# Hybrid attention, state-space and expert layer: the expert loops written out, and two unsplit weight slabs per expert instead of three

## The chip, the core and the metric

The kernel runs on one core of one Trainium2 chip. The core has TensorE for matrix products, VectorE (DVE in the profile), ScalarE (ACT), GpSimd (POOL), SyncE (SP), which here issues the weight transfers, and 16 DMA engines. The metric is the device time of one execution in microseconds (us); lower is better.

## What is computed

One decoder layer for 256 tokens of width 1024 in float32. A first part (attention and a Mamba-2 mixer) is untouched by the change. The second part is a mixture of experts: each token goes to 4 of 32 experts.

```python
def moe_ffn(h, w_router, b_router, w_gate_up, b_gate_up, w_down, b_down):
    ...
    def expert_block(args):
        xblk, e = args
        gu = jnp.matmul(xblk, w_gate_up[e]) + b_gate_up[e]
        g = jnp.minimum(gu[:, 0::2], SWIGLU_LIMIT)
        u = jnp.clip(gu[:, 1::2], -SWIGLU_LIMIT, SWIGLU_LIMIT)
        act = (u + 1.0) * (g * jax.nn.sigmoid(SWIGLU_ALPHA * g))
        return jnp.matmul(act, w_down[e]) + b_down[e]
```

For each expert `w_gate_up[e]` is 1024 x 2048 and `w_down[e]` is 1024 x 1024. Their 12 MB are read once.

## The kernel before

**Slabs.** The weights of an expert come in 12 slabs of 1 MB (256 rows by 1024 columns): slabs 0 to 3 are the first half of the columns of `w_gate_up`, 4 to 7 the second half, 8 to 11 are `w_down`. SP issues one transfer for each (line 493), in the order `LOADS`, into six slots: raw 0 to 3, a part of `work`, and `gate_s`. A slot is filled again when its slab has been read; SP waits for that, and the waits stand in one queue.

**Split and unsplit.** Products must keep nearly float32 accuracy. A split slab is taken apart: ScalarE rounds it to a high part (`hi_part`, line 1376, tiles `w_hi` or `deep_hi`), VectorE subtracts that from the slab and so makes the low part (`lo_part`, line 1902, tiles `w_lo` or `deep_lo`), and TensorE multiplies with both at its fast float32r rate (line 1003). Four ring buffers hold the parts. For slab 6 (`POOLED`) GpSimd makes the low part (line 623). An unsplit slab (`NATIVES`) is multiplied as plain float32 out of its slot (line 998): nothing for ScalarE and VectorE, more time on TensorE. Before, slabs 0, 4 and 8 are unsplit.

**One expert on TensorE.** Slabs 0 to 3; the transposes of the one-hot matrix (1037, 1040); slabs 4, 5; `turn_act(0)`; slab 6; a gather for a later expert (954); slab 7; another gather; slabs 8, 9; `turn_act(1)` (1029), which transposes the second half of the activation; `combine` (974), which adds the previous expert's result to the output; slabs 10, 11. After slab 3 and after slab 7 a half of the hidden layer is complete: ScalarE copies one part of each sum over (`half`, 1386), VectorE adds it (`summing`, 1907) and forms the activation: `clamps` (1913, 1914), a sigmoid on ScalarE (1391), `swiglu` (1918, 1920). TensorE turns it, ScalarE and VectorE split the turned block (`at_hi_part` 1399, `at_lo_part` 1926; tile `actT`). Slabs 8 and 9 need the first half of `actT`, slabs 10 and 11 the second, that is `at_lo_part(1)`.

**Order and loops.** Each engine's order inside an expert is written out by hand, in the functions `expert` of the engines, and waits are on semaphore counts. An engine does its instructions in their order. TensorE, SP and GpSimd run a loop of 4 rounds over a body of 8 experts (`Fori`, `TURNED` = 8); ScalarE and VectorE have experts 0 to 7 written out, a loop of 2 rounds for experts 8 to 23, and experts 24 to 31 written out. In the loops the counts to wait for are computed in registers.

## Time and profile before

| | us |
|---|---|
| median of 3 runs | 1556.65 (1554.06 to 1558.92) |
| the profiled execution | 1554.14 |
| its span in the trace | 1552.3 |
| first TensorE product of expert 0 | 473.1 |
| last TensorE product of expert 31 ends | about 1540.7 |

| engine | busy us | share of the span |
|---|---|---|
| TensorE products | 1481.4 | 95% |
| VectorE | 1200.6 | 77% |
| ScalarE | 1025.0 | 66% |
| GpSimd | 199.4 | 13% |

The busy share is a mean over both parts of the layer. The 32 experts take 1067 us of the span, and the change touches them alone. An expert takes nearly 33 us, so one microsecond in each is 32 us of the total. A busy TensorE only says that its queue had a product in it. The views that decide are the chain of waits and the timelines of the engines within one expert.

### The profile page before, as it was taken

The page shows a single profiled execution, that of the slowest core. Times are in us where ns is not written, and L with a number is a line of the kernel's source. Part 1 is how long each engine was busy: PE and PEld are TensorE (multiplying, and loading weights), DVE is VectorE, ACT ScalarE, POOL GpSimd, SP SyncE. Part 2 cuts the span into 40 slices and gives each one's busy share as a digit, 9 for nine tenths or more (in the row PEclk, how much of TensorE's full clock was granted, in tenths as well). Part 3 has the DMA queues.
Part 4 walks back from the last instruction along what each step waited for, and adds up shares of the span by engine and source line. Part 5 has one row for each costly group of instructions (what it writes and reads, how often), then busy time and mean ns, then how long its engine had stood idle before and what let it go on. Part 6 is the DMA issues. An engine that isn't in the chain of part 4 may idle for free.

```text
span 1552.3 us, 19463 instructions
## 1 busy us (share of the span) xinstructions
PE 1481.4 (95%) x6733; PEld 1078.5 (69%) x6733; DVE 1200.6 (77%) x1242; ACT 1025.0 (66%) x1067; POOL 199.4 (13%) x101
## 2 busy tenths in 40 slices
PE   4999999999969999999999999989999989999997
PEld 3877799888746676666676666656666656666765
DVE  3766677777648888888788888778888878888886
ACT  3654565465427777777777777667777767777774
POOL 3000001211201111111111111111211111211111
PEclk9999999999969999999999999999999999999999
DMA  7543355343547999999999999989999999999994
GB/s 225 170 155 122 107 190 179 119 153 122 162 143 271 379 391 389 390 386 348 368 395 388 387 382 382 362 298 387 388 391 386 380 339 372 392 385 388 387 376 182
DMA packets 136389, 470.28 MB, mean 303 GB/s; under 512 B 7476, under 2 KB 7552, under 8 KB 136208
## 3 DMA queue, kind: packets, MB, share of 16 engines
q1 hardware_dynamic: 134720, 464.02, 80.6%
q0 software_dynamic: 1552, 4.78, 1.2%
q8 instruction: 63, 1.03, 0.3%
q14 instruction: 54, 0.44, 0.1%
HBM read 467.73 MB, written 1.05 MB: 302 GB/s over the span
## 4 chain that ended last, share of the span: by engine, by line
PE 74%; DMA 10%; DVE 7%; issue 4%; ACT 3%; POOL 1%; SPq 0%; DVEq 0%; ACTq 0%; POOLq 0%
PE pt L1003 24%; PE pt L998 16%; PE pu L645 15%; DMA gate_s<-in_w_gate_up 8%; PE pu L683 4%; DVE w_lo L1902 3%; PE pu L974 2%; PE pt L1016 2%; PE pb L954 2%; DMA raw<-in_w_gate_up 1%; DMA raw<-in_w_in 1%; PE pt L707 1%; DVE summed L1907 1%; DVE deep_lo L1902 1%; PE pb L1037 1%
## 5 line engine op out<-in xcount | busy, mean ns | idle before, releaser
L1902 DVE TENSOR_TENSOR w_lo<-raw,w_hi 128x2048 fp32r<-128x2048 f32 x144 | 327.8, 2285 | 72.2 <-ACT w_hi L1376 72.2
L1376 ACT ACTIVATE w_hi<-raw 128x2048 fp32r<-128x2048 f32 x144 | 273.5, 1910 | 55.7 <-DMA raw<-in_w_gate_up 35.5
L1003 PE MATMUL pt<-w_hi,part_b 128*128 128x512 f32 x576 | 246.9, 429 | 2.1 <-DVE w_lo L1902 2.1
L998 PE MATMUL pt<-raw,part_b 128*128 128x512 f32 x512 | 246.2, 604 | 0.0
L1003 PE MATMUL pt<-w_lo,part_b 128*128 128x512 f32 x576 | 225.4, 391 | 0.0
L623 POOL TENSOR_TENSOR w_lo<-gate_s,w_hi 128x2048 fp32r<-128x2048 f32 x24 | 113.1, 4711 | 717.7 <-ACT w_hi L1376 717.7
L1493 DVE TENSOR_TENSOR w_lo<-raw,w_hi 128x2048 fp32r<-128x2048 f32 x56 | 128.8, 2317 | 56.5 <-ACT w_hi L1122 56.5
L645 PE MATMUL pu<-w_hi,part_a 128*128 128x512 f32 x512 | 166.1, 397 | 1.9 <-DVE part_a L1511 1.9
L998 PEld LDWEIGHTS pt<-raw,part_b 128*128 128x128 f32 x512 | 98.9, 193 | 85.0 <-issue 79.4
L1907 DVE TENSOR_TENSOR summed<-pt,other_half 64x512 f32<-64x512 f32 x128 | 88.1, 688 | 66.7 <-ACT other_half L1386 66.0
L1003 PEld LDWEIGHTS pt<-w_hi,part_b 128*128 128x128 f32 x576 | 108.4, 188 | 34.0 <-issue 11.5
L1003 PEld LDWEIGHTS pt<-w_lo,part_b 128*128 128x128 f32 x576 | 108.4, 188 | 31.5 <-issue 11.5
L1122 ACT ACTIVATE w_hi<-raw 128x2048 fp32r<-128x2048 f32 x56 | 105.6, 1906 | 29.6 <-PE pu L645 21.7
L1902 DVE TENSOR_TENSOR deep_lo<-raw,deep_hi 128x2048 fp32r<-128x2048 f32 x48 | 109.7, 2285 | 18.2 <-ACT deep_hi L1376 18.2
L1003 PE MATMUL pt<-w_hi,actT 128*128 128x512 f32 x288 | 122.4, 425 | 0.0
L998 PE MATMUL pt<-work,actT 128*128 128x512 f32 x256 | 118.3, 604 | 3.4 <-DVE summed L1907 0.3
L1376 ACT ACTIVATE w_hi<-gate_s 128x2048 fp32r<-128x2048 f32 x48 | 91.9, 1914 | 38.6 <-DMA gate_s<-in_w_gate_up 28.4
L645 PEld LDWEIGHTS pu<-w_hi,part_a 128*128 128x128 f32 x512 | 96.1, 188 | 25.1 <-issue 3.4
L1003 PE MATMUL pt<-w_lo,actT 128*128 128x512 f32 x288 | 112.6, 391 | 0.0
L1376 ACT ACTIVATE deep_hi<-raw 128x2048 fp32r<-128x2048 f32 x48 | 91.7, 1909 | 12.3 <-DMA raw<-in_w_gate_up 8.9
L1016 PE MATMUL pt<-b_gu,b_sel 128*128 128x512 f32 x128 | 83.9, 656 | 16.6 <-issue 9.8
L645 PE MATMUL pu<-w_lo,part_a 128*128 128x512 f32 x256 | 99.6, 389 | 0.0
(300 smaller groups left out, 2655.1 us busy)
## 6 DMA issues: line engine op xcount, KB each, us to landing
raw<-in_w_gate_up SPq DMA_DIRECT2D x192, 1024.0 KB, 9.8
raw<-in_w_down SPq DMA_DIRECT2D x64, 1024.0 KB, 10.7
raw<-in_w_in SPq DMA_DIRECT2D x40, 1024.0 KB, 5.1
work<-in_w_gate_up SPq DMA_DIRECT2D x32, 1024.0 KB, 9.6
gate_s<-in_w_gate_up SPq DMA_DIRECT2D x32, 1024.0 KB, 11.3
work<-in_w_down SPq DMA_DIRECT2D x32, 1024.0 KB, 11.2
gate_s<-in_w_down SPq DMA_DIRECT2D x32, 1024.0 KB, 8.5
raw<-in_w_o_ssd SPq DMA_DIRECT2D x8, 1024.0 KB, 5.3
```

Source lines behind the costliest of these rows:

```text
L623: pool.tensor_tensor(ring_lo[q], slots[slot_of(POOLED)], ring_hi[q], ALU.subtract).then_inc(pooled_lo, 1)
L645: last_mm = pe.matmul(dst, stat_parts[a], move_parts[b], start=first and q == 0, stop=last and q == 2)
L683: mm = pe.matmul(dst, (w_hi, w_lo)[a][:, (g + s) % RING, kk, P * t:P * (t + 1)], hT[b][:, k, :], start=k == 0 and q == 0 and t % 2 == 0, s ...
L954: mm = pe.matmul(dst[:, GROUP * ROWS * part:GROUP * ROWS * (part + 1)], h2s[part][:, t, P * c:P * (c + 1)], p_tr[:, buf, t, :, :].rearrang ...
L998: mm = pe.matmul(pt[:, b, :], operand[:, k, :].bitcast(F32), in_rows[slot_of(s)][:, kk, N * b:N * (b + 1)], start=opens, stop=last and kk ...
L1003: mm = pe.matmul(pt[:, b, :], operand[:, k, :], ring[q].rearrange("p a n -> p (a n)")[:, cols], start=opens and part == 0, stop=last and k ...
L1016: pe.matmul(pt[:, b, :], b_sel[:, :], b_gu[:, D * u + N * b:D * u + N * (b + 1)], start=True, stop=False)
L1122: act.activation(w_hi[:, g % RING, :, :], raw[:, g % RAW, :, :], ACT.Copy).then_inc(hi_ready, 1)
L1376: act.activation(ring_hi[ring_of(to, s)], slots[slot_of(s)], ACT.Copy).then_inc(hi_ready, 1)
L1493: dve.tensor_tensor(w_lo[:, g % RING, :, :], raw[:, g % RAW, :, :], w_hi[:, g % RING, :, :], ALU.subtract).then_inc(lo_ready, 1)
L1902: dve.tensor_tensor(ring_lo[q], slots[slot_of(s)], ring_hi[q], ALU.subtract).then_inc(lo_ready, 1)
L1907: dve.tensor_tensor(summed[at, :], pt[at, b, :], other_half[at, :], ALU.add).then_inc(sum_read, 1)
```

## The change

Three things, all in the experts' part:

1. The loops over experts are gone on all five engines. 32 experts are written out, and waits are on constants.
2. `NATIVES` is (0, 4): slab 8 is split like the others. `LOADS` and `ROW_BLOCKS` follow: the `w_down` slabs come in the order 8, 9, 10, 11, so slab 8 lands in raw 2 and 10 in `work`.
3. ScalarE and VectorE make one more part per expert, and their order changes. ScalarE: `sigmoid(0)` ahead of `hi_part(7)`, then 8 and `at_hi_part(0)`, 9; `hi_part(10)` after `gathered(1)`. VectorE: `lo_part(8)` behind `lo_part(7)`, and `lo_part(9)` between `summing(1, 1)` and `clamps(1)`.

```diff
-NATIVES = (0, 4, 8)
+NATIVES = (0, 4)
...
-ROW_BLOCKS = (1, 0, 2, 3)
-LOADS = (1, 2, 0, 3, 5, 6, 4, 7, 9, 10, 8, 11)
+ROW_BLOCKS = (1, 0, 2, 3, 1, 0, 2, 3, 0, 1, 2, 3)
+LOADS = (1, 2, 0, 3, 5, 6, 4, 7, 8, 9, 10, 11)
...
-            with sp.Fori(0, EXPERTS // TURNED) as i:
-                for j in range(TURNED):
-                    expert(i, j, i * TURNED + j)
+            for e in range(EXPERTS):
+                expert(*divmod(e, TURNED), e)
...
                 one_hot_turned()
+                sigmoid(0)
                 hi_part(j, 7)
-                sigmoid(0)
+                hi_part(j, 8)
+                at_hi_part(0)
                 hi_part(j, 9)
-                at_hi_part(0)
-                hi_part(j, 10)
                 gathered(0)
                 half(1, 0)
                 half(1, 1)
                 gathered(1)
+                hi_part(j, 10)
+                sigmoid(1)
                 hi_part(j, 11)
-                sigmoid(1)
                 at_hi_part(1)
...
                 lo_part(j, 7)
+                lo_part(j, 8)
                 at_lo_part(0)
-                lo_part(j, 9)
                 summing(1, 0)
                 summing(1, 1)
+                lo_part(j, 9)
                 clamps(1)
                 bias_select(i, j + 1).then_inc(bsel_ready, 1)
                 lo_part(j, 10)
```

The other engines' loops go in the same way as SP's.

VectorE in the middle of an expert, from the second part of `swiglu(0)` to `at_lo_part(1)`, before (a row with `w_lo` or `deep_lo` is one `lo_part`):

```order
L1920 SCALAR_TENSOR_TENSOR actv<-uc,sig 128x256 [waits glu_ready]
L1902 TENSOR_TENSOR w_lo<-raw,w_hi 128x2048 [waits hi_ready]
L1926 TENSOR_TENSOR actT<-pa,actT 128x4x64 [waits at_hi]
L1902 TENSOR_TENSOR w_lo<-raw,w_hi 128x2048 [waits hi_ready]
L1907 TENSOR_TENSOR summed<-pt,other_half 64x512 [waits half_ready] x2
L1913 TENSOR_SCALAR gm<-summed 128x256 [waits sum_read]
L1914 TENSOR_SCALAR uc<-summed 128x256
L1892 TENSOR_SCALAR b_sel<-ones,esel 64x64
L1902 TENSOR_TENSOR w_lo<-raw,w_hi 128x2048 [waits hi_ready]
L1918 TENSOR_TENSOR sig<-gm,sig 128x256 [waits sig_ready]
L1920 SCALAR_TENSOR_TENSOR actv<-uc,sig 128x256 [waits glu_ready]
L1902 TENSOR_TENSOR deep_lo<-gate_s,deep_hi 128x2048 [waits hi_ready]
```

The same stretch after the change:

```order
L1894 TENSOR_TENSOR deep_lo<-raw,deep_hi 128x2048 [waits hi_ready]
L1894 TENSOR_TENSOR w_lo<-raw,w_hi 128x2048 [waits hi_ready]
L1918 TENSOR_TENSOR actT<-pa,actT 128x4x64 [waits at_hi]
L1899 TENSOR_TENSOR summed<-pt,other_half 64x512 [waits half_ready] x2
L1894 TENSOR_TENSOR w_lo<-raw,w_hi 128x2048 [waits hi_ready]
L1905 TENSOR_SCALAR gm<-summed 128x256 [waits sum_read]
L1906 TENSOR_SCALAR uc<-summed 128x256
L1884 TENSOR_SCALAR b_sel<-ones,esel 64x64
L1894 TENSOR_TENSOR w_lo<-work,w_hi 128x2048 [waits hi_ready]
L1910 TENSOR_TENSOR sig<-gm,sig 128x256 [waits sig_ready]
L1912 SCALAR_TENSOR_TENSOR actv<-uc,sig 128x256 [waits glu_ready]
L1894 TENSOR_TENSOR deep_lo<-gate_s,deep_hi 128x2048 [waits hi_ready]
```

Two low parts stood between `summing(1, 1)` and `at_lo_part(1)`, which is the row behind the last one shown; now three stand there. Two stood, and still stand, between `swiglu(0)` and the sums.

TensorE from the end of the second gather into slab 8, before:

```order
L954 MATMUL pb<-p_tr,part_a 128x256 x3
L1020 REGISTER_ALU [waits at_lo]
L987 REGISTER_ALU [waits sum_read]
L998 MATMUL pt<-work,actT 128x512 [waits slot_in4]
L998 MATMUL pt<-work,actT 128x512
L1020 REGISTER_ALU
L998 MATMUL pt<-work,actT 128x512 [waits sum_read]
L998 MATMUL pt<-work,actT 128x512
L991 REGISTER_ALU
L1003 MATMUL pt<-w_hi,actT 128x512 [waits lo_ready]
```

and after:

```order
L952 MATMUL pb<-p_tr,part_a 128x256 x3
L1001 MATMUL pt<-w_hi,actT 128x512 [waits lo_ready,sum_read,at_lo]
L1001 MATMUL pt<-w_lo,actT 128x512
L1001 MATMUL pt<-w_hi,actT 128x512
L1001 MATMUL pt<-w_lo,actT 128x512
L1001 MATMUL pt<-w_hi,actT 128x512 [waits sum_read]
L1001 MATMUL pt<-w_lo,actT 128x512
L1001 MATMUL pt<-w_hi,actT 128x512
L1001 MATMUL pt<-w_lo,actT 128x512
L1001 MATMUL pt<-deep_hi,actT 128x512 [waits lo_ready]
```

Four float32 products have become eight float32r products, slab 9 follows with its own wait for its low part, and the register instructions are gone.

## Rows read from the trace of the kernel before

**Rows 1.** Chain that ended last, one expert's end: start us, us, what.
```profile
760.50 3.70 PE pt L998 x8
764.20 1.85 PE pt L1003 x8
...
766.27 1.85 PE pu L974 x8
768.12 3.67 PE pt L1003 x16
...
771.85 0.47 PE pt L1016
...
837.11 0.47 PE pt L1016
```
**Rows 2.** Timeline of GpSimd, once per expert: start us, us, instruction [idle before].
```profile
481.34 6.06 POOL L623 TENSOR_TENSOR w_lo<-gate_s,w_hi 128x2048 fp32r<-128x2048 f32 x1 [54.14 <-ACT w_hi L1376]
...
711.48 4.54 POOL L623 TENSOR_TENSOR deep_lo<-gate_s,deep_hi 128x2048 fp32r<-128x2048 f32 x1 [28.58 <-ACT deep_hi L1376]
747.30 5.29 POOL L623 TENSOR_TENSOR w_lo<-gate_s,w_hi 128x2048 fp32r<-128x2048 f32 x1 [31.27 <-ACT w_hi L1376]
...
978.26 4.54 POOL L623 TENSOR_TENSOR deep_lo<-gate_s,deep_hi 128x2048 fp32r<-128x2048 f32 x1 [28.68 <-ACT deep_hi L1376]
1018.47 6.02 POOL L623 TENSOR_TENSOR w_lo<-gate_s,w_hi 128x2048 fp32r<-128x2048 f32 x1 [35.68 <-ACT w_hi L1376]
...
1250.52 4.54 POOL L623 TENSOR_TENSOR deep_lo<-gate_s,deep_hi 128x2048 fp32r<-128x2048 f32 x1 [28.30 <-ACT deep_hi L1376]
1287.94 4.57 POOL L623 TENSOR_TENSOR w_lo<-gate_s,w_hi 128x2048 fp32r<-128x2048 f32 x1 [32.88 <-ACT w_hi L1376]
...
1517.15 4.55 POOL L623 TENSOR_TENSOR deep_lo<-gate_s,deep_hi 128x2048 fp32r<-128x2048 f32 x1 [28.13 <-ACT deep_hi L1376]
```
**Rows 3.** Windows in one expert, and after TensorE stood idle: us, busy by engine, clock, DMA share, GB/s.
```profile
912.00:932.00 20.00, 19.77 (x90) 13.63 (x90) 17.70 (x20) 14.37 (x17) 4.37 (x1) 1.00 1.02 403
902.00:907.00 5.00, 4.94 (x16) 2.46 (x15) 3.61 (x2) 4.87 (x5) 0.00 (x0) 1.00 0.95 261
...
1004.00:1007.00 3.00, 2.49 (x4) 1.30 (x5) 0.00 (x0) 0.00 (x0) 0.00 (x0) 0.63 1.02 380
```
**Rows 4.** Chain that ended last: one transfer in the experts' part.
```profile
898.05 11.61 DMA gate_s<-in_w_gate_up
```
**Rows 5.** Timeline of ScalarE at the loop's middle turn.
```profile
1011.83 1.92 ACT L1376 ACTIVATE w_hi<-raw 128x2048 fp32r<-128x2048 f32 x1 [9.34 <-issue]
```
**Rows 6.** Timeline of TensorE at the same turn.
```profile
1004.51 0.59 PE L1016 MATMUL pt<-b_gu,b_sel 128*128 128x512 f32 x1 [2.83 <-issue]
```
**Rows 7.** Chain that ended last: SP at the first turn.
```profile
717.06 5.55 issue
```
**Rows 8.** Timeline of VectorE at the end of the same expert as rows 1.
```profile
759.69 0.68 DVE L1907 TENSOR_TENSOR summed<-pt,other_half 64x512 f32<-64x512 f32 x1 [0.83 <-ACT other_half L1386]
760.59 0.69 DVE L1907 TENSOR_TENSOR summed<-pt,other_half 64x512 f32<-64x512 f32 x1 [0.22 <-ACT other_half L1386]
761.32 0.29 DVE L1913 TENSOR_SCALAR gm<-summed 128x256 f32<-128x256 f32 x1
...
761.90 2.28 DVE L1902 TENSOR_TENSOR deep_lo<-raw,deep_hi 128x2048 fp32r<-128x2048 f32 x1
764.10 0.41 DVE L1918 TENSOR_TENSOR sig<-gm,sig 128x256 f32<-128x256 f32 x1
...
764.88 2.29 DVE L1902 TENSOR_TENSOR w_lo<-gate_s,w_hi 128x2048 fp32r<-128x2048 f32 x1
767.20 0.42 DVE L1926 TENSOR_TENSOR actT<-pa,actT 128x256 fp32r<-128x256 f32 x1
```
**Rows 9.** The page's part on transfers: a slab that travels nearly alone.
```profile
raw<-in_w_o_ssd SPq DMA_DIRECT2D x8, 1024.0 KB, 5.3
```
**Rows 10.** Chain that ended last: four float32 records after TensorE's 2.83 us idle.
```profile
1005.10 3.31 PE pt L998 x4
```

More of the change, by code:

```diff
@@ L187, in expert_slab_source @@
         w, col = (w_gate_up, D * (s // 4)) if s < 8 else (w_down, 0)
-        at = 2 * P * ROW_BLOCKS[s % 4]
+        at = 2 * P * ROW_BLOCKS[s]
         rows = w[0, bass.ds(e, 1), at:at + 2 * P, col:col + D]
@@ L626, in _ @@
             pool.nop().then_inc(pooled_lo, 1)
-            with pool.Fori(0, EXPERTS // TURNED) as i:
-                for j in range(TURNED):
-                    low_part(i, j)
+            for e in range(EXPERTS):
+                low_part(*divmod(e, TURNED))
             pool.wait_ge(tables, 2)
@@ L993, in slab @@
                         for kk in range(2):
-                            k = 2 * ROW_BLOCKS[s % 4] + kk
+                            k = 2 * ROW_BLOCKS[s] + kk
                             cols = slice(D * kk + N * b, D * kk + N * (b + 1))
@@ L1091, in _ @@
             first_gather()
-            with pe.Fori(0, EXPERTS // TURNED) as i:
-                for j in range(TURNED):
-                    expert(i, j, 0)
+            for e in range(EXPERTS):
+                expert(*divmod(e, TURNED), 0)
             n_over = pe.value_load(over_i[0:1, 0:1], min_val=0, max_val=OVER // TURNED)
@@ L1460, in _ @@
                 act.activation(dst, src, ACT.Copy).then_inc(first_read[0], 1)
-            expert(0, 0, 0, True, True)
-            for j in range(1, TURNED):
-                expert(0, j, 0, False, True)
-            with act.Fori(1, EXPERTS // TURNED - 1) as i:
-                for j in range(TURNED):
-                    expert(i, j, 0, False, True)
-            for j in range(TURNED):
-                expert(EXPERTS // TURNED - 1, j, 0, False, j + 1 < TURNED)
+            for e in range(EXPERTS):
+                expert(*divmod(e, TURNED), 0, e == 0, e + 1 < EXPERTS)
             n_over = act.value_load(over_i[0:1, 0:1], min_val=0, max_val=OVER // TURNED)
@@ L1980, in _ @@
             dve.wait_ge(opened, 1)
-            expert(0, 0, 0, True, True)
-            for j in range(1, TURNED):
-                expert(0, j, 0, False, True)
-            with dve.Fori(1, EXPERTS // TURNED - 1) as i:
-                for j in range(TURNED):
-                    expert(i, j, 0, False, True)
-            for j in range(TURNED):
-                expert(EXPERTS // TURNED - 1, j, 0, False, j + 1 < TURNED)
+            for e in range(EXPERTS):
+                expert(*divmod(e, TURNED), 0, e == 0, e + 1 < EXPERTS)
             n_over = dve.value_load(over_i[0:1, 0:1], min_val=0, max_val=OVER // TURNED)
```

## The prediction

> **What bounds the kernel now.** Only the experts change, so I read the stretch from 473 us on. I began with the chain of waits. At the end of an expert it runs on TensorE without a gap: slab 8 takes 3.70 us, slab 9 1.85, `combine` 1.85, slabs 10 and 11 3.67, and the next expert opens at once, at 771.85 [rows 1]. Two experts later the same product starts at 837.11, so an expert in which TensorE never waits lasts 65.26 / 2 = 32.63 us. That is the first number to beat.
>
> The second view is a clock for all 32 experts: GpSimd works once in each, on slab 6. From 481.34 to 1517.15 there are 31 intervals [rows 2]. Three are long: 711.48 to 747.30, 978.26 to 1018.47 and 1250.52 to 1287.94, that is 35.82, 40.21 and 37.42, together 113.45. The other 28 take 922.36 us, 32.94 each. The three lie where the loops turn. There ScalarE stands 9.34 us with nothing to wait for [rows 5], TensorE 2.83 us [rows 6], SP 5.55 us in the turn before it [rows 7].
>
> The third view is the transfers. Between 912 and 932 they run at 403 GB/s, with the DMA engines busy all the time; for five microseconds around the start of the expert it is 261 [rows 3]. 12 slabs are 12.58 MB, which at 403 GB/s take 31.2 us. The transfer of slab 6 is under way for 11.61 us [rows 4], while a slab that travels nearly alone in the first part of the layer needs 5.3 [rows 9]: the queue is full. So TensorE (32.63) and the transfers (31.2, and more with the slow stretch) are both close to the period. The 0.31 by which 32.94 is over 32.63 is what the transfers cost TensorE.
>
> The fourth view is VectorE at the end of an expert, because the change puts work there. After the last sum it forms the clamps, makes a low part, finishes the activation, makes another low part, and then `at_lo_part(1)` [rows 8]. That one starts at 767.20 and ends at 767.62. TensorE starts slab 10, which needs it, at 768.12 [rows 1]. The slack is about 0.4 us. This is the number on which the forecast hangs.
>
> **The change part by part.** All sums are made against the profiled execution, 1554.14 us (span 1552.3 and 1.84 around it). The median of the runs is 2.5 us above it, and I don't shift the forecast for that.
>
> *Loops written out.* The three turns cost 113.45 - 3 x 32.94 = 14.6 us. The trace has straight code as well: ScalarE and VectorE do experts 0 to 7 and 24 to 31 without a loop, and the only long idle time of ScalarE that nothing explains is that of rows 5, inside its loop. TensorE's body of eight experts is straight too and runs at 32.63 per expert. I take the whole 14.6 us as gained. Bounds: nothing gained, if reading straight code costs at some places what a turn cost, and 14.6. The register instructions that compute counts fall away as well; on TensorE the opening product of an expert stands 0.47 us in the chain [rows 1], twice what a float32r product takes (1.85 / 8 = 0.23), so at most 0.24 is to be had there, and the same at the middle of the expert: between 0 and 0.48 x 32 = 15 us. I take 0, since both openings also follow a wait for another engine, and keep 15 for the range.
>
> *Slab 8 on TensorE.* Eight float32r products at the rate of slab 9 take 1.85 instead of 3.70 [rows 1]: 1.85 us less per expert, 59 in all, if nothing else were late.
>
> *Slab 8 on ScalarE.* One more high part, 1.92 us [rows 5]. ScalarE was busy 66% of the span, and the three high parts ahead of the second half's sums are three as before (7, 8, 9 for 7, 9, 10). What goes behind the sums, `hi_part(10)`, has to be there when VectorE starts `lo_part(10)`, 2.2 us later than before by the next step. Its cost on the path is 0. If that cover were gone it would be up to 1.92 per expert; the row that speaks against it is VectorE's, which is later still.
>
> *Slab 8 on VectorE, and the new order.* One more low part, 2.28 us. `lo_part(8)` and `lo_part(7)` stand where 7 and 9 stood, ahead of the sums: no change there. But behind the sums there are now three low parts instead of two, the first ahead of the clamps. Step by step, with the distances from rows 8, and the sums where they are now, since TensorE's work up to slab 7 is the same:
> `lo_part(9)` starts at 761.32 in place of the clamps and takes 2.20 (from 761.90 to 764.10, start to start). The clamps start at 763.52. `lo_part(10)` follows 0.58 later, at 764.10; `swiglu(1)` at 766.30; `lo_part(11)` 0.78 later, at 767.08; `at_lo_part(1)` 2.32 later, at 769.40, and it ends at 769.82. The sum before slab 8 ends at 760.37 and slab 8 starts at 760.50, so a hand-over takes 0.13. Slab 10 starts at 769.95.
> It started at 768.12. **The end of an expert is 1.83 us later, although TensorE has 1.85 us less to do in it.** TensorE stands 1.3 us before slab 9 (its low part is ready at 763.6, slab 8 is done at 762.35), about 1.7 before `turn_act(1)` and about 0.6 before slab 10, 3.7 in all. None of these waits can move ahead: `lo_part(9)` stands behind the sums on VectorE, and the sums need slab 7. The other waiter behind VectorE is ScalarE's sigmoid and `at_hi_part(1)`, which follow in time. Per expert 32.63 + 1.83 = 34.46; the cost is 1.83 x 32 = 58.6 us.
>
> *Transfers.* Nothing is added: the same 12 slabs. Slab 8's slot comes free after its low part and no longer after TensorE has used it, and slab 0 into raw 2 is asked for earlier by that. At 34.46 us per expert the transfers need 31.2, or 33 with the slow stretch, so the queue empties once in each expert and the 0.31 us that they cost goes: 0.31 x 28 = 8.7 us gained. Bounds 0 and 8.7.
>
> *Sum.* 1554.1 - 14.6 + 58.6 - 8.7 = 1589.4. With the clock of the whole phase it is the same: 32 x 34.46 = 1102.7 for the 1067.6 from the first product to the last, 35.1 more.
>
> **The rivals.** *A, slower still: the transfers stay on the path.* VectorE's `lo_part(11)` frees `gate_s`; slab 6 then travels 11.61 us [rows 4], and ScalarE's high part of it comes ahead of the copies that the next sums need. That ring closes in about 32.8 us now. Lengthened by the 2.20 of a low part it gives 35.0, 2.4 over 32.63: 1554.1 - 14.6 + 2.4 x 32 - 8.7 = 1607.6. It decides if the transfer still takes over 11 us when the queue is no longer full; the 5.3 us of rows 9 speak against it.
>
> *B, on the other side: faster.* VectorE's extra low part is hidden, because VectorE reaches the sums earlier or its parts overlap TensorE's waits otherwise than I read. Then the transfers bound, at the 32.94 of today: only the turns go, 1554.1 - 14.6 = 1539.5, and if the slow stretch goes too, 31.2 per expert, 1554.1 - 14.6 - 1.74 x 32 = 1483.8. The point from which it decides is a start of `at_lo_part(1)` no later than 0.4 us after today's. For it speaks that VectorE is busy only 77% of the span; against it that its idle time lies ahead of the sums and not behind them, where rows 8 show none.
>
> *C, slower by the clock.* When TensorE had stood 2.83 us, its granted clock was 0.63 of full in the three microseconds from 1004, a mean of its two levels 2.4 and 1.2 GHz [rows 3], and four records took 3.31 us [rows 10] where half of slab 8 takes 1.85 [rows 1]. With stalls of 1.3 and 1.7 us in each expert this may come once per expert: 1.46 x 32 = 47 more, 1636. Against it: 1.85 us of dense products lie between the two, and neither is near 2.83.
> The Trainium skill, page "TensorE: Matmul & The Clock Gate", section "HAM oscillation — how this bites in real kernels", says that waits between groups of products throttle the engine again, so that each next group starts at half rate. By that rule the change would pay in every expert; that it happens after a long stall the trace agrees, for short ones it shows nothing.
>
> *D, the turns are not gained.* Straight code is read in at the same cost: 1589.4 + 14.6 = 1604.
>
> *E, no difference.* The two effects cancel within 0.3%, about 5 us, which is what a measurement of this kernel can tell from no change: the end of the expert would be only about 0.5 to 0.9 us later.
>
> **How the numbers follow.** Forecast 65%, A 8%, B 12%, C 5%, D 7%, E 3%. Faster by over 0.3% is B, 0.12; within 0.3% is E, 0.03; slower is the rest, 0.85. The forecast's own range is 1574 (the registers' 15 us are gained) to 1598 (the transfers' 8.7 are not), and one hand-over of 0.13 to 0.2 us counted too often or not at all adds 6 at either end: 1568 to 1604. A and D reach to 1612. That leaves out B, C and E, 20%. The range is 1568 to 1612, the likeliest time 1589.
>
> **What would show each step.** In the profile after: VectorE's `at_lo_part(1)` 8.1 us after the last sum ends (769.40 against 761.28), and no idle time between them; TensorE standing before slab 9, before the turn of the activation and before slab 10, with VectorE named as what ended it; GpSimd's intervals near 34.5 us, without three long ones; the transfer of slab 6 down to 6 or 8 us from 11.6; TensorE's clock at 1.00 in all of the experts' part. The forecast is wrong if GpSimd's intervals are under 33, if the three long intervals are still there, if TensorE's idle time per expert is far from 3.7 us, or if the clock falls in every expert.

## The result and the profile after

The changed kernel takes 1599.32 us (median of 4 runs, 1597.96 to 1604.19), the kernel before 1555.36 (1553.57 to 1558.92) beside it. The ratio is 1.0287, with a 95% interval of 1.0265 to 1.0308: slower by about 44 us. Predicted were 1589, with a range of 1568 to 1612. The profiled execution is the slowest of the four, 1604.19; its span is 1602.3.

First the busy shares, from the page of the changed kernel:

```profile
PE 1449.1 (90%) x6733; PEld 1068.2 (67%) x6733; DVE 1255.3 (78%) x1274; ACT 1076.2 (67%) x1099; POOL 201.0 (13%) x101
```

TensorE is busy 32 us less than before and the kernel is slower. No engine is closer to full than TensorE was, so the loss must lie in waits.

The timeline of GpSimd is the clock of the experts again, as in [rows 2] (start, duration, instruction, idle before it):

```profile
481.63 4.59 POOL L622 TENSOR_TENSOR w_lo<-gate_s,w_hi 128x2048 fp32r<-128x2048 f32 x1 [53.78 <-ACT w_hi L1373]
523.97 4.57 POOL L622 TENSOR_TENSOR w_lo<-gate_s,w_hi 128x2048 fp32r<-128x2048 f32 x1 [37.74 <-ACT w_hi L1373]
...
1564.09 4.57 POOL L622 TENSOR_TENSOR w_lo<-gate_s,w_hi 128x2048 fp32r<-128x2048 f32 x1 [30.08 <-ACT w_hi L1373]
```

No interval is long as the three at the turns of the loops were. The last 30 are (1564.09 - 523.97) / 30 = 34.67 us each; the first is 42.34, and I come back to it. Against [rows 2] the account of the two profiled executions is: the turns -14.6, 31 x (34.67 - 32.94) = +53.6, the first interval +7.7, together +46.7 of the 50.05 between 1604.19 and 1554.14. Another 3.1 lie behind the last of these instructions, in the last expert.

An interval of this clock, from one expert to the next, is called the period below.

The chain that ended last shows one expert's end, the place of [rows 1] (start us, us, what):

```profile
883.99 0.69 DVE summed L1899
884.71 2.29 DVE w_lo L1894
887.01 0.20 DVE gm L1905
...
887.57 2.20 DVE w_lo L1894
889.77 0.34 DVE sig L1910
890.14 0.42 DVE actv L1912
890.56 2.20 DVE deep_lo L1894
892.79 0.44 DVE actT L1918
893.27 3.92 PE pt L1001 x16
897.25 0.47 PE pt L1014
```

Before, this stretch of the chain was TensorE alone. Now it is VectorE from the second sum to `at_lo_part(1)`: sum, `lo_part(9)`, clamps, `lo_part(10)`, `swiglu(1)`, `lo_part(11)`, and only then the gathered block. Start of the second sum to start of `at_lo_part(1)` is 892.79 - 883.99 = 8.80 us; the prediction's step had 769.40 - 760.59 = 8.81.

TensorE's timeline over the same end, the three rows of it that waited (the bracket gives the idle time and what ended it):

```profile
887.06 0.50 PE L1001 MATMUL pt<-w_hi,actT 128*128 128x512 f32 x1 [1.10 <-DVE w_lo L1894]
890.71 0.41 PE L1027 MATMUL pa<-ident,actv 128*128 128x128 f32 x2 [1.54 <-DVE actv L1912]
893.27 0.50 PE L1001 MATMUL pt<-w_hi,actT 128*128 128x512 f32 x1 [0.30 <-DVE actT L1918]
```

It stands before slab 9, before `turn_act(1)` and before slab 10, 2.94 us in all, each time for VectorE. The weight load of the third (PEld, a record of its own) starts no earlier than the product:

```profile
893.27 0.19 PEld L1001 LDWEIGHTS pt<-w_hi,actT 128*128 128x128 f32 x1 [0.73 <-DVE actT L1918]
```

From the page, the transfers that answer to [rows 4]: the time from issue to landing is down from 11.3 us on the page of before.

```profile
gate_s<-in_w_gate_up SPq DMA_DIRECT2D x32, 1024.0 KB, 7.1
```

The window of a whole expert (us, busy by engine, granted clock, DMA share, GB/s):

```profile
900.00:935.00 35.00, 31.89 (x138) 22.20 (x137) 30.79 (x29) 26.26 (x25) 5.24 (x1) 1.00 1.01 371
```

The clock is full there, unlike after the loop's turn in [rows 3], and it reads 1.00 from 500 us to 1580.

### The profile page after: what moved, and what is told of

Its sections match the earlier page's. It is cut to its first block, busy times and chain, and to the rows that moved or that the text cites. A ratio compares the mean times of both kernels' runs of the same rounds, so it can differ in the third digit from the quotient of the medians.

```text
span 1602.3 us, 17425 instructions
## 1 busy us (share of the span) xinstructions
PE 1449.1 (90%) x6733; PEld 1068.2 (67%) x6733; DVE 1255.3 (78%) x1274; ACT 1076.2 (67%) x1099; POOL 201.0 (13%) x101
## 4 chain that ended last, share of the span: by engine, by line
PE 69%; DVE 23%; ACT 5%; issue 2%; DMA 1%; DVEq 0%; SPq 0%; ACTq 0%
PE pt L1001 27%; PE pu L643 14%; PE pt L996 12%; DVE w_lo L1894 9%; DVE deep_lo L1894 5%; PE pu L681 4%; PE pt L1014 2%; DVE summed L1899 2%; DVE gm L1905 1%; ACT other_half L1383 1%; ACT w_hi L1373 1%; DMA raw<-in_w_in 1%; PE pb L952 1%; PE pb L1035 1%; DVE actT L1918 1%
## 5 line engine op out<-in xcount | busy, mean ns | idle before, releaser
L622 POOL TENSOR_TENSOR w_lo<-gate_s,w_hi 128x2048 fp32r<-128x2048 f32 x32 | 150.7, 4708 | 990.2 <-ACT w_hi L1373 990.2
L996 PE MATMUL pt<-raw,part_b 128*128 128x512 f32 x512 | 242.5, 596 | 0.0
L1001 PE MATMUL pt<-w_hi,actT 128*128 128x512 f32 x384 | 158.0, 412 | 31.3 <-DVE w_lo L1894 17.6
L1001 PE MATMUL pt<-w_lo,actT 128*128 128x512 f32 x384 | 150.6, 392 | 0.0
L1001 PEld LDWEIGHTS pt<-w_hi,actT 128*128 128x128 f32 x384 | 72.0, 187 | 72.9 <-DVE w_lo L1894 24.5
L1383 ACT ACTIVATE other_half<-pt 64x512 f32<-64x512 f32 x128 | 75.8, 592 | 50.3 <-PE pt L1001 49.6
L1894 DVE TENSOR_TENSOR w_lo<-work,w_hi 128x2048 fp32r<-128x2048 f32 x48 | 109.4, 2280 | 0.0
```

Of the source, the lines that this page charges most:

```text
L622: pool.tensor_tensor(ring_lo[q], slots[slot_of(POOLED)], ring_hi[q], ALU.subtract).then_inc(pooled_lo, 1)
L996: mm = pe.matmul(pt[:, b, :], operand[:, k, :].bitcast(F32), in_rows[slot_of(s)][:, kk, N * b:N * (b + 1)], start=opens, stop=last and kk ...
L1001: mm = pe.matmul(pt[:, b, :], operand[:, k, :], ring[q].rearrange("p a n -> p (a n)")[:, cols], start=opens and part == 0, stop=last and k ...
L1383: act.activation(other_half[ROWS * b:ROWS * (b + 1), :], pt[ROWS * (1 - b):ROWS * (2 - b), b, :], ACT.Copy).then_inc(half_ready, 1)
L1894: dve.tensor_tensor(ring_lo[q], slots[slot_of(s)], ring_hi[q], ALU.subtract).then_inc(lo_ready, 1)
```

## The experiments

Times are medians. Each was run beside the kernel before on the same chip, and the ratios are to that: 1557.03, 1557.21, 1554.33 and 1555.74 us in the four sets. Where two kernels stand in different sets, the ratios compare them better than the times. The expectations name runs by number: the first is the loops alone, the third VectorE's order, the fifth `combine` ahead of slab 9, the last the low part of slab 9 ahead of the sums. They are told here by question.

| kernel | us (runs) | ratio, 95% interval |
|---|---|---|
| loops out alone | 1540.82 (1536.34 to 1548.71) | 0.9881, 0.9843 to 0.9918 |
| slabs and orders alone, in the loops | 1613.96 (1612.88 to 1617.74) | 1.0357, 1.0321 to 1.0394 |
| low part of slab 9 small | 1579.83 (1575.92 to 1583.73) | 1.0141, 1.0086 to 1.0195 |
| low part of slab 11 behind `at_lo_part(1)` | 1580.45 (1577.59 to 1580.64) | 1.0166, 1.0144 to 1.0187 |
| before, loops out, low part 10 ahead of the clamps | 1537.05 (1536.28 to 1542.32) | 0.9873, 0.9847 to 0.9899 |
| the change in another order on VectorE | 1544.42 (1542.94 to 1544.61) | 0.991, 0.9875 to 0.9945 |
| and `combine` ahead of slab 9 | 1542.65 (1541.84 to 1543.7) | 0.9896, 0.9876 to 0.9915 |
| other order, low part of slab 9 small | 1517.36 (1515.57 to 1518.07) | 0.9732, 0.9712 to 0.9752 |
| `combine` ahead, low part 9 ahead of the sums | 1584.16 (1583.99 to 1586.11) | 1.0189, 1.0167 to 1.021 |
| other order, low part 9 ahead, high part 7 early | 1521.07 (1520.75 to 1523.83) | 0.9788, 0.9771 to 0.9805 |
| other order, low parts of two engines together | 1548.24 (1547.19 to 1550.63) | 0.9931, 0.9912 to 0.995 |

### What each half of the change does

The kernel before with its loops written out and nothing else:

```diff
-            with sp.Fori(0, EXPERTS // TURNED) as i:
-                for j in range(TURNED):
-                    expert(i, j, i * TURNED + j)
+            for e in range(EXPERTS):
+                expert(*divmod(e, TURNED), e)
```

> The kernel before with nothing changed but the loops: all 32 experts written out, three unsplit slabs, the old orders. Theory A (the loss is VectorE's three low parts behind the sums; writing out is a gain): the three long intervals of GpSimd go, 14.6 us, so about 1541 us against 1555.4 (1536 to 1546), and intervals of 32.6 to 32.9 us throughout. Rival B (straight code costs on its own, read in beside the weight transfers): 1565 to 1600.

Measured 1540.82. The loops alone gain 1.2%. Its profiled execution, the slowest of its four at 1548.71, has one long first interval of 39.96 us; the section on the first expert comes back to it.

The other half: `NATIVES`, `LOADS` and the two orders of the change, with the loops kept.

```diff
-NATIVES = (0, 4, 8)
+NATIVES = (0, 4)
...
-LOADS = (1, 2, 0, 3, 5, 6, 4, 7, 9, 10, 8, 11)
+LOADS = (1, 2, 0, 3, 5, 6, 4, 7, 8, 9, 10, 11)
```

> The other half of the change alone: two unsplit slabs and the new orders, but the loops of the kernel before. Theory A: the 34.66 us intervals of the changed kernel and three long ones, 1599 + 10 to 15 = 1609 to 1614 us. Rival B (straight code is the cost): near 1555 to 1560.

Measured 1613.96, inside the expectation. GpSimd's timeline has the three long intervals again; the first of them:

```profile
726.25 4.56 POOL L623 TENSOR_TENSOR w_lo<-gate_s,w_hi 128x2048 fp32r<-128x2048 f32 x1 [30.18 <-ACT w_hi L1376]
766.00 4.56 POOL L623 TENSOR_TENSOR w_lo<-gate_s,w_hi 128x2048 fp32r<-128x2048 f32 x1 [35.19 <-ACT w_hi L1376]
```

They are 39.75, 40.24 and 42.06 us against 34.73 for the others, 17.9 more in all. So the two halves are separate: in ratios the loops are worth 1.0357 - 1.0287 = 0.7% (11 us) with the new slabs and 1.2% (18 us) with the old, around the 14.6 predicted (the first pair's intervals leave room for about 4 to 18), and the slabs with their orders cost about 3.6 to 4.1%.

### Is it the number of low parts behind the sums, or their cover?

The prediction priced "three low parts instead of two". Two runs test that count. In the first the changed kernel gets its third low part behind the gathered block again:

```diff
-                lo_part(j, 11)
                 at_lo_part(1)
+                lo_part(j, 11)
```

> The changed kernel with one line moved: VectorE's low part of slab 11 comes behind the gathering of the 64 rows (`at_lo_part(1)`) instead of ahead of it, so that two low parts stand between the second sum and that gathering, as in the kernel before, and the third behind it. Theory (by the profile of the changed kernel at 883 to 898 us): the gathering is then done at 892.0 instead of 893.2, but TensorE is busy with the four products of `combine` until 892.97, since it stood 1.10 us ahead of slab 9 and 1.54 ahead of turn_act(1) before that; slab 10 starts at 892.97 instead of 893.27 and its first weight load is hidden, so 0.3 to 0.5 us per expert are gained, and the time is 1583 to 1590 us. The rest of the loss is in the two waits ahead, which the first two low parts make because slab 8 now gives them 1.85 us of cover and not 3.70. Rival (the third low part alone makes the loss, as the prediction's count of low parts has it): slab 10 goes back to 7.6 us behind the opening of slab 8, and the time falls to 1541 to 1550 us.

Measured 1580.45, 2.6 us under the expected 1583 to 1590 and far from the rival's 1541 to 1550. The chain at the same end of an expert:

```profile
870.82 2.29 DVE w_lo L1894
...
873.67 2.20 DVE w_lo L1894
...
877.22 1.85 PE pu L972 x8
879.07 3.62 PE pt L1001 x16
```

and TensorE's waits one expert later:

```profile
907.26 0.50 PE L1001 MATMUL pt<-deep_hi,actT 128*128 128x512 f32 x1 [0.92 <-DVE deep_lo L1894]
910.91 0.41 PE L1027 MATMUL pa<-ident,actv 128*128 128x128 f32 x2 [1.51 <-DVE actv L1912]
```

The wait of 0.30 us before slab 10 is gone and slabs 10 and 11 take 3.62 us instead of 3.92, 0.60 per expert together; the period is 34.07. The other two waits stay. With two low parts between the sums and `at_lo_part(1)`, as many as before the change, TensorE still stands 2.43 us. In the kernel before it had slab 8's 3.70 us [rows 1] to do while VectorE made them; the changed slab 8 gives 1.85. I call that the cover: work that TensorE has to do while VectorE's chain runs.

The second run is the other side: the kernel before with its loops out, and one of its two low parts moved ahead of the clamps, as in the change.

```diff
+                lo_part(j, 10)
                 clamps(1)
                 bias_select(i, j + 1).then_inc(bsel_ready, 1)
-                lo_part(j, 10)
```

> The kernel before with its loops written out (the first run, 1540.8 us) and one line moved: VectorE's low part of slab 10 comes ahead of the clamps of half 1 instead of behind them. Between the second sum and the gathering of the 64 rows there are still two low parts, as before; only their place differs. Theory (it is the number of low parts ahead of the gathering that costs, 2.2 us each): 1538 to 1545 us, the gathering at the same time after the sums. Rival (what costs is that the low parts stand ahead of the clamps, and so delay swiglu(1) and everything behind it): TensorE stands ahead of turn_act(1) by about 1.5 us in each expert, period 1 us longer or more: 1565 to 1600 us.

Measured 1537.05, no slower than with the loops out alone. The place ahead of the clamps costs nothing there. In its chain the same end of an expert has no wait:

```profile
923.23 3.67 PE pt L996 x8
926.90 1.85 PE pt L1001 x8
...
928.97 1.84 PE pu L972 x8
930.81 3.76 PE pt L1001 x16
```

So two low parts behind the sums cost nothing here and 2.43 us of waiting per expert in the run before. But they are not the same two. Here only slab 10's stands ahead of `swiglu(1)`, and slab 9's is made ahead of the sums; there slab 9's and 10's both stand ahead of it, and slab 9 itself waits for the first. TensorE has 1.85 us less cover there and VectorE 2.2 us more to do ahead of the activation, where the turn here comes 0.65 us after it (927.94 to 928.59 in the timelines). No run takes one of the two away alone. The cause is VectorE's chain behind the sums against TensorE's work beside it, and the change moved both ends the wrong way; how much each end costs is not shown.

### Cutting one low part

The changed kernel with the low part of slab 9 made for 32 columns of its first half (most of that low part is left out, so the products with it use what the buffer held):

```diff
+                    if s == 9:
+                        dve.tensor_tensor(ring_lo[q][:, 0, 0:32], slots[slot_of(s)][:, 0, 0:32], ring_hi[q][:, 0, 0:32],
+                                          ALU.subtract).then_inc(lo_ready, 1)
+                        return
```

> The changed kernel, with lo_part(9) cut to 32 of its 2048 columns: the low part of slab 9 is left out but for that, the instruction and its signals stay. Theory A: at_lo_part(1) comes 2.2 us earlier, TensorE no longer stands before slab 9, the end of the expert falls to about 0.2 us under the 32.63 us of before: 32.4 to 32.9 us per expert, 1530 to 1545 us in all. Rival C (the load of ScalarE or the transfers hold the expert at 34.66): above 1580.

Measured 1579.83, 35 us above the expected range. The timeline of VectorE says where the 2.1 us went:

```profile
906.42 0.19 DVE L1895 TENSOR_TENSOR deep_lo<-raw,deep_hi 128x32 fp32r<-128x32 f32 x1
...
908.08 2.29 DVE L1898 TENSOR_TENSOR w_lo<-work,w_hi 128x2048 fp32r<-128x2048 f32 x1 [0.91 <-ACT w_hi L1373]
```

`lo_part(10)` comes 0.91 us too early for ScalarE's high part, and `swiglu(1)` is queued behind it. TensorE waits for the activation instead (1.64 us at 911.32, 1.86 in most experts), and the intervals are 33.6 us where nothing else happens. That is what the prediction named for `hi_part(10)`: it was free only as long as VectorE was later. In 10 of the 31 intervals, 34.6 us long, the clock came on top. The chain in one of them:

```profile
945.39 3.35 PE pu L972 x8
```

and the window behind it:

```profile
945.00:948.00 3.00, 3.00 (x9) 2.42 (x10) 2.74 (x3) 2.57 (x3) 0.00 (x0) 0.52 1.02 356
```

`combine` takes 3.35 us instead of 1.85 at a granted clock of 0.52, near the lower of the two levels (1.2 GHz of 2.4), after TensorE had stood 1.86 us.

### The order on VectorE

All the work of the change, with other places behind the sums:

```diff
-                lo_part(j, 9)
                 clamps(1)
                 bias_select(i, j + 1).then_inc(bsel_ready, 1)
-                lo_part(j, 10)
+                lo_part(j, 9)
                 swiglu(1)
-                lo_part(j, 11)
+                lo_part(j, 10)
                 at_lo_part(1)
+                lo_part(j, 11)
```

> The changed kernel with VectorE's order behind the sums put otherwise and nothing else: summing(1,1), clamps(1), bias_select, lo_part(9), swiglu(1), lo_part(10), at_lo_part(1), lo_part(11). The same work, the same slabs. Theory A: two low parts ahead of at_lo_part(1) again; slab 9 waits some 1.9 us for its low part, which eats slab 8's gain, so 32.6 plus 0.3 us per expert, 1541 us (1533 to 1552). Rival C (one more low and one more high part cost time wherever they stand, because VectorE and ScalarE are too full): intervals stay near 34.7 us, about 1599.

Measured 1544.42, 55 us less than the changed kernel and 12.6 less than the one before beside it. Its chain at an expert's end:

```profile
927.94 2.21 DVE w_lo L1894
930.19 2.13 PE pt L1001 x8
...
932.54 1.85 PE pu L972 x8
934.39 3.66 PE pt L1001 x16
```

One wait of more than 0.3 us is left, 1.67 us for the low part of slab 9. Behind it TensorE has slab 9 and `combine` to do while VectorE finishes the activation and `lo_part(10)`. The period is 32.95 us, against 34.67. So another order takes back nearly the whole loss; splitting slab 8 does not cost it as such. But the order does no more than come level with the kernel of the old slabs and no loops (1540.82): splitting slab 8 takes 1.85 us from TensorE and gives nothing.

Why nothing? Three runs look for the next bound. First `combine` ahead of slab 9, to fill that wait:

```diff
                 slab(8, actT, nothing)
+                combine(i, j)
                 slab(9, actT, nothing)
                 turn_act(1)
-                combine(i, j)
```

> The changed kernel with VectorE's order of the third run (the low part of slab 9, swiglu(1), the low part of slab 10, the gathering of the 64 rows, the low part of slab 11) and with TensorE's four products of `combine` moved from behind slab 9 to ahead of it. In the third run slab 9 waited up to 2.1 us for its low part, and `combine` (1.85 us) came behind it. Theory: the wait is filled by `combine`, slab 10 starts about 0.5 us earlier in each expert, the period goes from 32.95 to 32.4 us, 31 x 0.5 = 16 us less than the third run: 1527 to 1535 us. Rival: slab 10 or the transfers set the period already, and the time stays at 1541 to 1545. Second rival: TensorE's one wait only moves, from ahead of slab 9 to ahead of `combine` or of turn_act(1), period 32.8: 1538 to 1541.

Measured 1542.65, inside the first rival. TensorE's wait moved from slab 9 to slab 10, where it stands 1.11 us for `at_lo_part(1)`, since `combine` no longer lies between the turn and slab 10. The chain runs through VectorE on to slab 11:

```profile
927.84 2.20 DVE w_lo L1894
...
930.83 2.20 DVE w_lo L1894
933.06 0.42 DVE actT L1918
933.49 2.21 DVE deep_lo L1894
935.74 2.12 PE pt L1001 x8
```

In this order VectorE from the sums through all three low parts to slab 11 is the bound.

Then the third run's order with the low part of slab 9 made small, as above (most of it is left out):

> The third run's order, with the low part of slab 9 cut to 32 of its columns (it leaves most of that low part out, so that the products with it use what stood in the buffer before). VectorE has about 2.2 us less per expert, ahead of swiglu(1). Theory (in the third run VectorE's chain behind the sums still sets the period, 32.95 us): slab 9 waits no more, the period falls by about 1.2 us to 31.7, 1500 to 1512 us. Rival (the transfers bound the third run already, at about 32.8 us per expert): 1535 to 1543 us, with TensorE or ScalarE waiting for slabs instead.

Measured 1517.36: 27 us less from 2.1 us less of VectorE's work in each expert, so VectorE's chain was the bound and the transfers were not. The size was missed by 5 us: the period is 32.1 us, not 31.7, and ScalarE's sigmoid and `lo_part(11)` are the next in its chain.

Then the real low part, moved where it might be free, ahead of the sums of half 1:

```diff
                 at_lo_part(0)
+                lo_part(j, 9)
                 summing(1, 0)
                 summing(1, 1)
                 clamps(1)
                 bias_select(i, j + 1).then_inc(bsel_ready, 1)
-                lo_part(j, 9)
```

> The kernel of the fifth run (1542.7 us) with VectorE's low part of slab 9 moved from behind the clamps of half 1 to ahead of the two sums of half 1. There VectorE waits 0.60 us for ScalarE's copy today; the high part is ready at 923.96 us in that run's profile, ahead of the gathering of half 0 at 924.5. So two low parts stand behind the sums instead of three. Theory (the chain sums, clamps, low part 9, swiglu(1), low part 10, gathering, low part 11, slab 11 sets the period there, 32.86 us): the sums start 1.6 us later, the rest needs 2.2 less, but swiglu(1) then waits about 0.2 us for ScalarE's sigmoid; slab 11 ends 0.3 to 0.6 us earlier, and the time is 1524 to 1534 us. Rival (TensorE's own work and the transfers, 1 MB in 2.7 us, bound it at 32.8 us already): 1538 to 1543 us.

Measured 1584.16, slower than both cases. VectorE and TensorE at that place:

```profile
945.58 1.40 DVE L1899 TENSOR_TENSOR summed<-pt,other_half 64x512 f32<-64x512 f32 x2
```

```profile
946.36 0.47 PE L1001 MATMUL pt<-w_hi,actT 128*128 128x512 f32 x1 [1.59 <-issue]
```

I had overlooked who waits for the sums. Slab 8 writes the accumulator `pt` that the first sum reads, so TensorE stood 1.6 to 2.3 us with nothing that could go ahead, 1.77 on average. The profile calls this wait "issue"; the sum that ends at about 946.3 is its releaser by the code (`sum_read`). Before slab 10 it stood another 0.93 us in each expert for `at_lo_part(1)`, since `combine` does not lie ahead of that slab in this kernel either.

### A version that beats both

The third run's kernel with that low part ahead of the sums, and time made for it. ScalarE stood 1.98 us for the clamps of half 0, so `hi_part(7)` goes there, to bring VectorE to the sums earlier. `combine` stands behind `turn_act(1)` again, as in the third run.

```diff
-                sigmoid(0)
                 hi_part(j, 7)
+                sigmoid(0)
...
                 at_lo_part(0)
+                lo_part(j, 9)
                 summing(1, 0)
```

> The third run's kernel (1544.4 us) with two moves: VectorE's low part of slab 9 ahead of the two sums of half 1 (as in the last run, 1584.2), and on ScalarE the high part of slab 7 ahead of sigmoid(0). In the last run slab 8 stood until the first sum had freed its accumulator (sum begun at 945.58 us, slab 8 at 946.36), 1.6 to 2.3 us in each expert. ScalarE waits 1.98 us for the clamped half 0 there, which is the 1.90 of one high part; with it early VectorE no more waits 0.92 us for the high part of slab 7, the low part of slab 9 is done at about 926.3 us instead of 925.5 for the start of the sums in the fifth run, and slab 8 stands about 0.7 us. Theory (what set the period was the sums' place and then the three low parts behind them): TensorE stands only there, then runs slab 8, slab 9, turn_act(1), combine, slabs 10 and 11 without a wait; period 31.9 to 32.3 us, 1510 to 1525 us. Rival (VectorE's 29.7 us of work and its waits cannot be packed closer): slab 8 stands 1.5 us or more, and the time is 1540 to 1580.

Measured 1521.07, 0.9788 of the kernel before, which is 2.1% faster, and nothing is left out. Its chain is TensorE's again:

```profile
916.23 1.42 issue
917.65 3.90 PE pt L1001 x16
...
921.76 1.84 PE pu L972 x8
923.61 3.63 PE pt L1001 x16
```

The one wait left is slab 8's for the sum. It is 1.42 us here; over the experts it is 0.62 in half of them, as much as 1.87 in one, and 0.95 on average, where 0.7 was expected. Slabs 8 to 11, the turn and `combine` then run without a gap. Most intervals are 32.1 us. Against the 1584.16 us kernel slab 8 stands 0.82 us less on average, and the 0.93 before slab 10 are gone, because `combine` lies ahead of it again. No run has the early high part alone, so its share is not measured.

Of the runs that leave nothing out, only here does the split slab 8 pay: by the ratios it is 0.9% (some 14 us) under the kernels with three unsplit slabs and no loops. An earlier high part was not tried with those, but their TensorE alone needs the 32.63 us of an expert without waits [rows 1], and 32.1 is under that.

### The long first expert

In the profile of the changed kernel the first interval was 42.34 us. VectorE's timeline there, and GpSimd's low part of slab 6 from 481.63 for 4.59 us (shown above):

```profile
481.74 6.63 DVE L1894 TENSOR_TENSOR deep_lo<-work,deep_hi 128x2048 fp32r<-128x2048 f32 x1
```

The same instruction takes 2.28 us elsewhere. It began 0.11 us behind GpSimd's. TensorE then stood 4.90 us, and the clock was 0.60 from 486 to 493. The profiled execution with the loops out alone has the same, 0.04 us behind GpSimd's start at 482.40:

```profile
482.44 6.64 DVE L1893 TENSOR_TENSOR deep_lo<-work,deep_hi 128x2048 fp32r<-128x2048 f32 x1
```

So it does not hang on the split of slab 8. In [rows 2] GpSimd's is the long one, 6.06 us. To make it happen, VectorE was held back in expert 0 until GpSimd could begin:

```diff
+                if opens:
+                    dve.wait_ge(hi_ready, split_through(i, j, POOLED))
                 if j % GROUP == 0:
                     one_hots(i, j // GROUP + 1, 1 - buf, shift).then_inc(p_ready, 1)
                 lo_part(j, 5)
```

> The third run's kernel, with one wait added on VectorE in expert 0 alone: there it waits for the high part of slab 6 before it goes on, so that GpSimd's low part of slab 6 has begun when VectorE's low part of slab 5 is issued. In the profile of the changed kernel these two fell together in expert 0: VectorE's took 6.63 us instead of 2.28, GpSimd's 4.59, and TensorE stood meanwhile. Theory (a low part of VectorE that comes while GpSimd's runs is held until that one is done): VectorE's low part of slab 5 takes 6 to 7 us, GpSimd's stays at 4.6, and the time is the third run's plus 4 to 8 us, 1548 to 1552. Rival (the long one in that profile had another cause): both take what they took in the third run, 2.28 and 6.58 us, and the time is 1544 plus at most 1.

Measured 1548.24, in the range, but the ratio's interval overlaps the third run's (0.9912 to 0.995 and 0.9875 to 0.9945), so the rows decide and not the time. VectorE's timeline:

```profile
483.55 5.05 DVE L1881 TENSOR_TENSOR p_tr<-iota_r,slot 128x512 fp32r<-128x512 f32 x1
488.53 2.28 DVE L1894 TENSOR_TENSOR deep_lo<-work,deep_hi 128x2048 fp32r<-128x2048 f32 x1
```

and GpSimd's:

```profile
483.52 4.54 POOL L622 TENSOR_TENSOR w_lo<-gate_s,w_hi 128x2048 fp32r<-128x2048 f32 x1 [53.44 <-ACT w_hi L1373]
523.94 4.57 POOL L622 TENSOR_TENSOR w_lo<-gate_s,w_hi 128x2048 fp32r<-128x2048 f32 x1 [35.89 <-ACT w_hi L1373]
```

The expectation named the wrong victim: not the low part but the one-hot product ahead of it, which takes 0.68 us in the third run, started 0.03 us behind GpSimd's and took 5.05. The first interval is 40.42 instead of 34.84. Which of the two engines starts first decides which is held, and one expert lost 5.6 us by it. The added wait itself is 0.6 us of that. How often it happened in the runs without a profile can't be read; the profiled one was the slowest of its kernel in both cases, by 4.6 us over the next for the changed kernel and by 7.4 with the loops out alone.

## Why the prediction was right, and where it was off

*Direction and range held.* Slower by over 0.3% had 0.85, and the time is 10 us over the likeliest, inside the forecast's own range of 1568 to 1604.

*What bounds, and the loops.* That VectorE's chain at the end of an expert has little slack [rows 1, 8] was the right thing to watch: that chain is the critical one after the change. The turns' 14.6 us, taken as fully gained, measured 11 to 18, and with either pair of kernels the gain is clear of noise, which excludes rival D. The registers' 0 to 15 us stayed at 0: the opening product still stands 0.47 us in the chain.
The Trainium skill, page "Runtime: NRT & Kernel Launch", section "Instruction fetch mechanics", says that a taken branch to a place not yet read in stalls the engine for a fetch, and that straight code is read ahead. The long intervals at the turns agree, and that they are gone with the loops.

*VectorE's chain, right to 0.01 us.* Second sum to `at_lo_part(1)` was put at 8.81 and is 8.80. TensorE's three waits were put at 1.3, 1.7 and 0.6, and are 1.10, 1.54 and 0.30: 2.94 instead of 3.7. The prediction gave slabs 8 and 9 1.85 us each, which is what eight products add to a full queue. Ahead of a wait the last one's 0.39 us has nothing beside it: slab 8 lasts from 883.87 to 885.96, slab 9 from 887.06 to 889.17, 2.1 us each, and the waits are shorter by that.

*The step that was mis-sized: +1.83 per expert.* It is 34.67 - 32.63 = 2.04. The prediction let slabs 10 and 11 take their 3.67 after any wait. They take 3.92, since slab 10's start waits: the first product counts with 0.50 us and not with the 0.23 that one adds in a full queue. 0.16 of the 0.27 is a reading: the 3.67 of [rows 1] begin at 768.12, where `combine` ends, and slab 10's first product had started under it at 767.96. The other 0.11 is that this product is 0.50 us long and not 0.39. The run with `lo_part(11)` behind, where slab 10 does not wait, has 3.62. 0.21 x 32 = 6.7 us of the 10; 1.2 more are that the kernel before took 1555.36 beside it and not the 1554.14 that the sum starts from, and the rest is within the spread of the runs.
The Trainium skill, page "TensorE: Matmul & The Clock Gate", section "Step-by-step: what each phase is for", says that TensorE pulls weight loads ahead of products in flight. The traces agree: after the wait the first load and its product both start at 893.27, while in the run with `lo_part(11)` behind the load starts at 912.77, 0.23 us ahead of its product at 913.00, under `combine`.

*The count was the wrong name for the cause.* "Three low parts instead of two" gave the right sum, since the chain was added up in full. But taking the third away gained 0.60 us per expert and not 2.2. The cost was in the cover, 1.85 us less of TensorE's work beside VectorE's chain, and in the low parts ahead of the activation; the runs do not separate the two.

*Transfers.* The 0.31 us per expert that they cost went, as counted: landing in 7.1 us, and no wait of ScalarE for a transfer among the large ones. Rival A fell by that.

*`hi_part(10)` at 0.* Right, for the reason given; 0.91 us of its bound of 1.92 appeared as soon as VectorE was earlier.

*Rival C.* The clock stayed at 1.00 with waits of 1.10 and 1.54 us in every expert. The prediction took the rule cited beside it, that waits between groups throttle TensorE for the next, to mean a loss in every expert. That reached too far: the section's own example has longer waits than these. A lower clock is seen in the run with slab 9's small low part after 1.86 us, and not each time.

*Rival B* (the extra low part hidden) was possible, but needed another order: 1544.42 with VectorE's reordered, 1521.07 with slab 9's low part ahead of the sums and one high part moved too.

*Not foreseen at all:* the first expert's 7.7 us, by two engines' low parts that fell together. It stands in the profiled execution's sum, 1604.19; the median is 4.9 us under that.

## What to carry to other kernels

When work moves from the full engine to a half-empty one, price two things at the join: the new instruction in the other engine's serial chain, and the cover that the full engine's work gave to that chain. VectorE's busy share of 78% says nothing about it. Before giving up on such a move, put the results that another engine waits for first in the chain and the preparatory work behind them, or ahead of the last wait; and before moving anything ahead of an instruction, list who waits for it, the buffer that it frees as well.

## What the runs showed of the hardware

- *Two low parts at once.* A VectorE operation with two inputs from SBUF that began 0.03 to 0.11 us behind GpSimd's was held until GpSimd's 4.5 us were over: 6.63 and 6.64 instead of 2.28, 5.05 instead of 0.68. The other way round GpSimd's took 6.06 to 6.67. VectorE's sums, with one input from PSUM, kept their 0.69. The Trainium skill, page "SBUF — State Buffer", section "Who interferes with whom", says that the pair shared by the two is locked by whoever issues first, for the whole instruction, and the other blocks. The trace agrees.
- *The clamp pays too.* In the changed kernel the first clamp of half 0, a read and a write in SBUF, takes 1.81 us beside GpSimd's low part (873.58 to 875.39, GpSimd's from 870.67 for 4.57), 2.48 in every fourth expert, and 0.29 us for half 1. In the kernel before it takes up to 3.20, so this is no cost of the change.
- *The clock after a wait is not decided by its length alone.* In the run with slab 9's small low part TensorE waited 1.85 to 1.89 us before the turn in 24 experts; in 11 of them `combine` then took 2.5 to 3.4 us instead of 1.85, in the other 13 it did not. In the best version one wait of 1.87 us (1272.06) was followed by a granted clock of 0.63 from 1274 to 1277. In the run with slab 9's low part ahead of the sums there are seven waits of 2.24 to 2.27 us before slab 8: after one the clock was 0.73 (773.9 to 776.9), after the other six 1.00. What else decides is open.
